# Query up-projection of two latent-attention layers: plain and turning columns loaded in separate slabs

**Profile.** The page is one execution under the profiler, slowest core; times in us unless marked ns, Lnnn a source line. Parts: engine busy times, 40 slices in busy tenths (PEclk is TensorE's granted clock), DMA queues, the critical chain, the costliest instruction groups (busy, mean ns, idle before and its releaser), DMA issues. The chain is left out here.

```text
span 1275.3 us, 21693 instructions
## 1 busy us (share of the span) xinstructions
PE 1246.7 (98%) x8820; PEld 1149.0 (90%) x8820; DVE 815.4 (64%) x1119; ACT 616.2 (48%) x836; POOL 86.4 (7%) x73
## 2 busy tenths in 40 slices
PE   8999999999999999999999999999999989999997
PEld 7999999989998999999998889999999978999996
DVE  5665556687866655556798755545459986645554
ACT  5444436474536443445744654444465364544443
POOL 0000001100000000001432000000014210000000
PEclk9999999999999999999999999999999999999999
DMA  9566656563335555656535056655644334565560
GB/s 284 191 208 196 192 162 165 161 199 100 100 119 196 188 194 180 197 174 182 166 108 166 23 176 200 197 179 184 189 135 149 91 132 149 165 198 174 188 197 34
DMA packets 181461, 209.95 MB, mean 165 GB/s; under 512 B 32536, under 2 KB 158096, under 8 KB 181264
## 3 DMA queue, kind: packets, MB, share of 16 engines
q1 hardware_dynamic: 180944, 208.52, 52.4%
q10 hardware_dynamic: 448, 0.46, 0.2%
HBM read 207.92 MB, written 1.05 MB: 164 GB/s over the span
## 5 line engine op out<-in xcount | busy, mean ns | idle before, releaser
L1354 DVE TENSOR_TENSOR w_lo<-raw,w_hi 128x2048 fp32r<-128x2048 f32 (+2 forms) x198 | 441.7, 2234 | 273.1 <-ACT w_hi L999 272.5
L999 ACT ACTIVATE w_hi<-raw 128x2048 fp32r<-128x2048 f32 (+2 forms) x198 | 367.5, 1860 | 235.2 <-PE bank L1884 215.7
L1884 PE MATMUL bank<-n_hi,w_hi 128*128 128x256 f32 (+1 forms) x1600 | 455.6, 285 | 2.7 <-DVE w_lo L1354 2.7
L1884 PE MATMUL bank<-n_hi,w_lo 128*128 128x256 f32 (+1 forms) x1600 | 452.5, 283 | 0.0
L1884 PE MATMUL bank<-n_lo,w_hi 128*128 128x256 f32 (+1 forms) x1600 | 452.5, 283 | 0.0
L1884 PEld LDWEIGHTS bank<-n_hi,w_hi 128*128 128x128 f32 (+1 forms) x1600 | 305.1, 191 | 6.9 <-DVE w_lo L1354 3.8
L1884 PEld LDWEIGHTS bank<-n_lo,w_hi 128*128 128x128 f32 (+1 forms) x1600 | 305.2, 191 | 2.3 <-issue 0.5
L1884 PEld LDWEIGHTS bank<-n_hi,w_lo 128*128 128x128 f32 (+1 forms) x1600 | 305.1, 191 | 0.0
L1884 PE MATMUL bank<-w_hi,hid_hi 128*128 128x512 f32 (+1 forms) x472 | 182.7, 387 | 1.3 <-DVE hid_lo L1427 1.1
L1884 PE MATMUL bank<-w_lo,hid_hi 128*128 128x512 f32 (+1 forms) x472 | 180.7, 383 | 0.0
L1884 PE MATMUL bank<-w_hi,hid_lo 128*128 128x512 f32 (+1 forms) x472 | 180.2, 382 | 0.0
(11 more groups left out here) (257 smaller groups left out, 1523.4 us busy)
## 6 DMA issues: line engine op xcount, KB each, us to landing
raw<-in_w_ff_dram SPq DMA_DIRECT2D x64, 1024.0 KB, 5.2
raw<-in_w_in_dram SPq DMA_DIRECT2D x31, 1024.0 KB, 5.4
raw<-in_ffn_down_dram SPq DMA_DIRECT2D x22, 1024.0 KB, 4.9
raw<-in_ffn_up_dram SPq DMA_DIRECT2D x21, 1024.0 KB, 5.3
raw<-in_ffn_gate_dram SPq DMA_DIRECT2D x20, 1024.0 KB, 5.3
raw<-in_w_out_dram SPq DMA_DIRECT2D x12, 1024.0 KB, 5.0
raw<-in_w_uq_dram SPq DMA_DIRECT2D x8, 576.0 KB, 4.2
raw<-in_w_in_dram SPq DMA_DIRECT2D x12, 256.0 KB, 4.1
```

The source lines that it names most:

```text
L999: nc.scalar.activation(w_hi[:, s % SPLIT, c0:n], raw[:, s % RING, c0:n], ACT.Copy).then_inc(hi_ready, 1)
L1354: V.tensor_tensor(w_lo[:, s % SPLIT, c0:n], raw[:, s % RING, c0:n], w_hi[:, s % SPLIT, c0:n].bitcast(f32), ALU.subtract).then_inc(lo_ready, 1)
L1884: mm = MM(out, stat(k, a), mov(k, b), start=(first and k == 0 and n == 0), stop=(last and k == K - 1 and n == 2), skip_group_check=True)
```

**Old kernel.**

| what | value |
|---|---|
| median of 3 runs | 1277.55 us (1276.83 to 1277.84) |
| the profiled execution's own time | 1277.09 us |
| its span | 1275.3 us |
| TensorE matmul busy in the span | 1246.7 us (98%), 8820 instructions |
| VectorE busy | 815.4 us (64%), 1119 instructions |
| ScalarE busy | 616.2 us (48%), 836 instructions |
| GpSimd busy | 86.4 us (7%), 73 instructions |
| 1010 to 1060 us, layer 2: TensorE, VectorE, ScalarE busy | 46.65, 41.76, 26.96 us |
| granted TensorE clock | 0.999 |
| load of one query up-projection slab | 1 issue, 576 KB, 4.2 us to landing |

**Reference program.**

```python
def mla_attention(q_nope, q_rope, k_nope, k_rope, v):
    scale = (MLA_NOPE + MLA_ROPE) ** -0.5
    ...
        s = jnp.einsum('bqhd,bkhd->bhqk', qn, k_nope) + jnp.einsum('bqhd,bkd->bhqk', qr, k_rope)
        s = s.astype(jnp.float32) * scale
        ...
        p = jax.nn.softmax(jnp.where(causal, s, neg), axis=-1).astype(v.dtype)
        return jnp.einsum('bhqk,bkhd->bqhd', p, v)
```

**Modification.** The columns of the up-projection weights are loaded in another grouping: slab 0 holds the 32 turning columns of all 8 heads, slabs 1 and 2 the 64 plain columns of four heads each. One rotation turns all heads' queries. The plain and the turning part of a score are separate products of 64 rows each that add up in one bank; the turning one has the key copied into two of four places and zeros in the others, since two heads share 64 rows. The query's root, with the factor of the score, is now a scale per token in the instruction that masks a score and takes its maximum.

```diff
-CONST2 = [("decay", 1024), ("cos_i", 256), ("sin_i", 256), ("cos_m", 256), ("sin_m", 256)]
+CONST2 = [("decay", 1024), ("cos_i", 256), ("sin_i", 256)]
...
     n = len(order) // 2
-    upper, lower = (order[::2], order[1::2]) if a in ("swa", "dsa") else (order[:n], order[n:])
+    upper, lower = (order[::2], order[1::2]) if a in ("swa", "dsa", "mla") else (order[:n], order[n:])
...
-    return [(g,) for g in range(n)] if a == "mla" else [(g, g + 1) for g in range(0, n, 2)]
+    return [(g, g + 1) for g in range(0, n, 2)]
...
-        qm = region(0, 8, T)
+        qN, qR = region(0, 4, T), region(1024, 2, T)
-        kfull = region(4096, 8, T)
+        kN = region(4096, 4, T)
-        krR = region(7312, 1, T)
+        krR = region(5632, 2, T)
+        krx = work[:, 4:6, :]
...
-              ("topk", l, 1, 0, 4), ("topk", l, 1, 4, 8), ("proj", l, "rg"), ("uq", l, 1), ("rope", l, "uq0"),
-              ("retv", l), ("rope", l, "uq1"), ("uq", l, 2), ("uq", l, 3), ("s", l, "dsa", 0, 0),
+              ("topk", l, 1, 0, 4), ("topk", l, 1, 4, 8), ("proj", l, "rg"), ("uq", l, 1),
+              ("retv", l), ("rope", l, "uq"), ("uq", l, 2), ("s", l, "dsa", 0, 0),
...
-            return qm[0:MLA_Q, h, tok], kfull[0:MLA_Q, h, :]
+            r = slice(64 * (h % 2), 64 * (h % 2) + 64)
+            return qN[r, h // 2, tok], kN[r, h // 2, :]
+        def turned_operands(l, t, h):
+            m = h // 4
+            r = slice(64 * (h % 2), 64 * (h % 2) + 64)
+            return qR[r, m, t * P:t * P + P], krR[r, h // 2 % 2, :]
...
-                src = A["w_uq_2"][key[1] - 1].rearrange("(k p) c -> p k c", p=P)[:, :, 192 * key[2]:192 * key[2] + 192]
+                src = A["w_uq_2"][key[1] - 1].rearrange("(k p) (h c) -> k p h c", p=P, c=MLA_Q)
+                dst = raw[:, slot, 0:6 * 256].rearrange("p (k c) -> p k c", k=6)
+                for k in range(6):
+                    if key[2] == 0:
+                        turned = dst[:, k, :].rearrange("p (m o j c) -> p m o j c", m=2, o=2, j=2)
+                        for m in range(2):
+                            for odd in range(2):
+                                sp.dma_start(turned[:, m, odd], src[k, :, 4 * m + odd:4 * m + 4:2, HD:MLA_Q]).then_inc(raw_ready[slot], 16)
+                    else:
+                        heads = slice(4 * key[2] - 4, 4 * key[2])
+                        sp.dma_start(dst[:, k, :].rearrange("p (h c) -> p h c", c=HD), src[k, :, heads, 0:HD]).then_inc(raw_ready[slot], 16)
+                return
...
-                if st[0] == "rows":
-                    pool.wait_ge(r_ready, RN[st] + 1)
-                    scaled(st[1], "q", (con("cos_m"), con("sin_m")), rstd[:, 1, :])
-                    nc.gpsimd.tensor_copy(kfull[64:96, :, :], krR[64:96, 0, :].unsqueeze(1).to_broadcast([32, 8, T])).then_inc(kr_done, 1)
+                    nc.gpsimd.memset(krx, 0.0).then_inc(kr_zero, 1)
...
-                        nc.scalar.activation(xs1[0:64, 0, :], pb[0:64, 0:T], ACT.Copy)
-                        nc.scalar.activation(xs1[64:96, 0, :], pb[96:128, 0:T], ACT.Copy)
+                        for r in range(0, P, 32):
+                            nc.scalar.activation(krx[r:r + 32, r // 32 % 2, :], pb[96:128, 0:T], ACT.Copy)
-                    nc.scalar.activation(xs[0:MLA_Q, buf, :], pb[0:MLA_Q, :], ACT.Copy, scale=MLA_Q ** -0.5).then_inc(freed(st), 1)
+                    to = qN[:, 2 * n - 2:2 * n, :] if n else halves(xs[:, XSC[(l, "uq")][1], :])
+                    nc.scalar.activation(to, halves(pb[:, :]), ACT.Copy).then_inc(freed(st), 1)
...
-                        for i in range(2):
-                            r = slice(64 * i, 64 * i + 64)
-                            last = V.tensor_tensor(kfull[0:64, 4 * n + i:4 * n + 4:2, :], halves(pb[r, :]),
-                                                   rstd[r, 2:3, :].to_broadcast([64, 2, T]), ALU.mult)
+                        V.tensor_tensor(kN[:, 2 * n:2 * n + 2, :], halves(pb[:, :]), rstd[:, 2:3, :].to_broadcast([P, 2, T]), ALU.mult)\
+                            .then_inc(freed(st + (n,)), 1)
-                        ins = V.tensor_tensor_reduce(out=probs[:, buf, c], in0=pb[:, c], in1=mask_of(a, t), scale=-1.0, scalar=3e38,
+                        ins = V.tensor_tensor_reduce(out=probs[:, buf, c], in0=pb[:, c], in1=mask_of(a, t),
+                                                     scale=qscale[:, t:t + 1] if a == "mla" else -1.0, scalar=3e38,
+                    link(V.tensor_scalar(qscale[:, :], rcol[:, 0, 0, :], -MLA_Q ** -0.5, None, ALU.mult))
...
-                    for i in range(2):
-                        mm = features(pb[0:MLA_Q, i * T:i * T + T], s, 192, i * MLA_Q, MLA_Q, K=6, xn=on)
+                    for m in range(2):
+                        mm = features(pb[:, m * T:m * T + T], s, 256, m * P, P, K=6, xn=on)
-                            mm = MM(pb[:, i * nk:i * nk + nk], q_, k_[:, 0:nk], start=True, stop=True, skip_group_check=True)
+                            mm = MM(pb[:, i * nk:i * nk + nk], q_, k_[:, 0:nk], start=(a != "mla" or i == 0), stop=(a != "mla"), skip_group_check=True)
+                    for i in range(n if a == "mla" else 0):
+                        for pb, heads, full in sides:
+                            q_, k_ = turned_operands(l, t, heads[i])
+                            mm = MM(pb[:, i * nk:i * nk + nk], q_, k_[:, 0:nk], start=False, stop=True, skip_group_check=True)
-                    for n in range(2):
-                        for t in range(NT):
-                            mm = MM(pb[:, n * T + t * P:n * T + t * P + P], ones[:, :], rank_diag[:, n, t, :], start=True, stop=True)
+                    for t in range(NT):
+                        mm = MM(pb[:, t * P:t * P + P], ones[:, :], rank_diag[:, t, :], start=True, stop=True)
```

More of the change, by code:

```diff
@@ L50 @@
 NGAIN = _at
-CONST1 = [("ident", 128), ("perm64", 128), ("perm32", 128), ("perm96", 128), ("inv64", 1), ("blk", 8),
+CONST1 = [("ident", 128), ("perm64", 128), ("perm32", 128), ("inv64", 1), ("blk", 8),
           ("causal", 256), ("cmp_vis", 256), ("cos_a", 256), ("sin_a", 256), ("band", 256), ("cmp_mask", 256)]
-CONST2 = [("decay", 1024), ("cos_i", 256), ("sin_i", 256), ("cos_m", 256), ("sin_m", 256)]
+CONST2 = [("decay", 1024), ("cos_i", 256), ("sin_i", 256)]
 def columns(table):
@@ L91, in constants @@
     put("perm32", perm(16))
-    put("perm96", perm(16, 64))
     def inv(half):
@@ L114, in constants @@
     put("sin_i", np.sin(angles(16, rows)))
-    turned = (rows >= 64)[:, None]
-    put("cos_m", np.where(turned, np.cos(angles(16, rows)), 1.0))
-    put("sin_m", np.where(turned, np.sin(angles(16, rows)), 0.0))
     gamma = np.log1p(-np.exp2(-5.0 - np.arange(4)))
@@ L152, in schedule @@
               ("score", l, 0), ("idx", l, 0), ("sums", l, 1), ("idx", l, 1), ("idx", l, 2),
-              ("idx", l, 3), ("proj", l, "ckv"), ("proj", l, "aq"), ("score", l, 1), ("tables", l, "96"),
+              ("idx", l, 3), ("proj", l, "ckv"), ("proj", l, "aq"), ("score", l, 1),
               ("topk", l, 0, 0, 8), ("idx", l, 4), ("idx", l, 5), ("proj", l, "rk"), ("idx", l, 6),
@@ L157, in schedule @@
               ("uq", l, 0), ("ret", l, 0), ("ret", l, 1), ("ret", l, 2), ("ret", l, 3),
-              ("topk", l, 1, 0, 4), ("topk", l, 1, 4, 8), ("proj", l, "rg"), ("uq", l, 1), ("rope", l, "uq0"),
-              ("retv", l), ("rope", l, "uq1"), ("uq", l, 2), ("uq", l, 3), ("s", l, "dsa", 0, 0),
+              ("topk", l, 1, 0, 4), ("topk", l, 1, 4, 8), ("proj", l, "rg"), ("uq", l, 1),
+              ("retv", l), ("rope", l, "uq"), ("uq", l, 2), ("s", l, "dsa", 0, 0),
               ("s", l, "dsa", 0, 1), ("retn", l), ("s", l, "dsa", 1, 0), ("s", l, "dsa", 1, 1), ("ukv", l),
-              ("t", l, "dsa", 0, 0), ("t", l, "dsa", 0, 1), ("rety", l), ("rope", l, "uq2"), ("ukvv", l),
-              ("rope", l, "uq3"), ("t", l, "dsa", 1, 0), ("pv", l, "dsa", 0, 0), ("pv", l, "dsa", 0, 1), ("o", l, "dsa", 0),
-              ("t", l, "dsa", 1, 1), ("krope", l), ("s", l, "mla", 0, 0), ("s", l, "mla", 0, 1), ("s", l, "mla", 1, 0),
+              ("t", l, "dsa", 0, 0), ("t", l, "dsa", 0, 1), ("rety", l), ("ukvv", l),
+              ("t", l, "dsa", 1, 0), ("pv", l, "dsa", 0, 0), ("pv", l, "dsa", 0, 1), ("o", l, "dsa", 0),
+              ("t", l, "dsa", 1, 1), ("s", l, "mla", 0, 0), ("s", l, "mla", 0, 1), ("s", l, "mla", 1, 0),
               ("s", l, "mla", 1, 1), ("t", l, "mla", 0, 0), ("pv", l, "dsa", 1, 0), ("pv", l, "dsa", 1, 1), ("o", l, "dsa", 1),
@@ L181, in groups @@
     order = list(range(HEADS[a]))
-    if a == "mla":
-        return [order[g:g + per] for g in range(0, HEADS[a], per)]
     n = len(order) // 2
-    upper, lower = (order[::2], order[1::2]) if a in ("swa", "dsa") else (order[:n], order[n:])
+    upper, lower = (order[::2], order[1::2]) if a in ("swa", "dsa", "mla") else (order[:n], order[n:])
     return [half[g:g + per] for g in range(0, n, per) for half in (upper, lower)]
@@ L281, in two_blocks @@
```

(75 more changed lines are left out.)

**Predicted.** The prediction took TensorE, busy for 98% of the span, to bound the kernel. Its terms summed to minus 5.1 us per layer, 10.2 for two, perhaps 0.2 less for a hiccup, giving 1267.5 us, range 1262.5 to 1273.5.

**After the run.** About level: a run takes 0.46% less time than it did.

| what | before | after |
|---|---|---|
| median | 1277.84 us (1276.83 to 1278.91, 5 runs) | 1272.08 us (1270.21 to 1272.87, 5 runs) |
| ratio to before | | 0.9954, 95% interval 0.9940 to 0.9968 |
| the profiled execution's own time, its span | 1277.09, 1275.3 us | 1271.51, 1269.7 us |
| TensorE matmul busy | 1246.7 us | 1239.0 us |
| VectorE, ScalarE, GpSimd busy | 815.4, 616.2, 86.4 us | 801.6, 616.7, 66.3 us |

What follows compares the result with a forecast made beforehand.

Steps and rivals of the forecast that it cites:

- the 36 matmuls of the fourth slab: Query up-projection: three of four 4.23 us slabs stay, with 128 instead of 96 features each; minus 4.0 us per layer.
- a hiccup: Allowance on the whole gain, which was expected to arrive nearly whole: perhaps 0.2 us less.
- fourth slab, and the first rotation of the rest: Per layer on TensorE: one up-projection slab gone, minus 4.0 us, and one 512-column rotation gone, 0.86 us.
- two further rotations: Four 512-column rotations of 0.86 us each become one per layer; these are two of the three removed.
- the key's rotation on 512 columns: The key's rotation grows from 256 to 512 columns, adding 0.43 us per layer.
- half of the root's spreading: Half of the work spreading the query's root goes, minus 0.4 us per layer.
- latent attention's scores: Each head's score becomes two products of 64 rows: 7.4 us against 5.9, plus 1.5 per layer.
- all of layer 2, with small terms: Sum of all removed and added terms per layer: minus 5.1 us, 10.2 for two layers.
- the small pieces of the load: Regrouped first slab's 24 transfers of 128-byte pieces delay later slabs, starving TensorE over 6 us per layer: 1281 us, chance 0.05.

**Why the prediction was right in direction and short in size.**

The forecast was 1267.5 us, with a range of 1262.5 to 1273.5; the time is 1272.08 us. The direction and the range held; the gain is 5.8 us where the forecast had 10.0, a sum of 10.2 less 0.2.

**Main cause of the gain: TensorE's matmuls.** TensorE was busy for 98% of the span, and the forecast took the 36 matmuls of the fourth slab, which the query's up-projection no longer has, as time saved, 4.0 us a layer. That step held. With one of the three remaining slabs' 36 matmuls done twice, so that TensorE had four slabs' worth again, layer 2 took 112.16 us against 107.83, plus 4.33, and the kernel's median was 1278.71 us (1277.2 to 1277.6 us in its two runs with the clock at 0.998) against the 1277.2 of the kernel before. VectorE (13.8 us less busy than before the change) and GpSimd (20.1 us less) are as light in that kernel as in the changed one, and it has no gain left.

**Main cause of the shortfall: TensorE's granted clock, which the forecast left out.** It said that the gain would arrive nearly whole, with 0.2 us lost to a hiccup. This is the step that failed. The two rotations that went had stood between the sparse attention's scores and the latent attention's, where ScalarE is the limit. Without them TensorE runs up against ScalarE and stands still for 2.47 us in one piece, where it had idled for 1.61 and 0.45 us with work between. Around the end of that wait the granted clock mostly goes to 0.50 of full, 1.2 GHz, for 3.4 us or 6.8 us. One such stretch of 3.4 us costs 1.6 us (8.42 us between the same two lines instead of 6.83), and each of the changed kernel's two profiles holds 10 us at half clock, about 5 us of time by that price. In one of them all of it lies in the attention of the two layers, in the other a third lies near the start of the kernel. The mean clock of ten runs of the changed kernel is 0.993 to 0.997, that of 26 runs of the kernel before 0.997 to 0.999. With 1.4 us of the wait filled by matmuls done a second time, and nothing else changed, the wait was 1.11 us, the clock 0.998 or 0.999 in five of five runs and the time 1266.7 us. So the clock took back about 5 us (1272.1 less 1266.7 is 5.4), and at full clock the change is worth 1277.2 less 1266.7, 10.5 us, close to the forecast's sum of 10.2.

The Trainium skill, "TensorE: Matmul & The Clock Gate", section "What's actually happening", describes this gate as having two levels only, half rate when the engine has been idle and full rate when it has been busy. The traces agree: every fall here reads 0.50, and putting work into the idle time took the falls away. What they add is that the fall, around the end of a wait of 2.47 us, mostly runs on while the engine is at work again.

**The rest of the sum, at full clock.** These are differences of layer 2 between the kernel before and the one with the wait filled, read from start to start: the layer goes from 951.30 to 1063.38 us in the one and from 946.80 to 1053.04 in the other. The scores' row is the stretch from the first score to the end of the attention with its waits on VectorE and ScalarE taken off, 16.50 less 1.09 us before and 16.80 less 1.21 after.

| term, us a layer | forecast | measured |
|---|---|---|
| fourth slab, and the first rotation of the rest | -4.0 - 0.86 | -4.92 |
| two further rotations | -1.72 | -1.32 |
| the key's rotation on 512 columns | +0.43 | +0.43 |
| half of the root's spreading | -0.4 | -0.39 |
| latent attention's scores | +1.5 | +0.18 |
| all of layer 2, with small terms | -5.1 | -5.84 |

- Scores were mis-sized. Each head's score is now two products of 64 rows instead of one of 96. The forecast added durations, 0.71 and 1.13 us for eight records of 64 rows, and these hold the tail in which the next ones already run. By their starts, at full clock, 16 records of 128 columns take 0.90 to 0.99 us and 8 of 256 take 0.86, or 0.11 us each. A record of 96 rows and 256 columns took 0.22 before:

```profile
1053.75 1.89 PE L2200 MATMUL bank<-scr 96*128 96x256 f32 x8
1055.48 0.60 PE L2208 MATMUL bank<-cst,probs 128*128 128x128 f32 x4
```

  So a score in two 64-row products costs almost what one 96-row product did. The Trainium skill, "TensorEngine Tiling (Array Packing)", section "Key Properties", says that different tiles can load weights and multiply in parallel. The starts here agree, 0.11 against 0.22 us a record where the row halves alternate. Without the turned half of the scores the kernel took 1269.04 us, 2.6 us less than the changed kernel on the same chip where the forecast's sizes give 7.4, though at a lower clock, which hides part of the difference.
- The two rotations gave 1.32 of 1.72 us; the other 0.4 is the longer wait, 2.47 us where there were 1.61 and 0.45.
- In layer 1 the gain is 4.87 us at full clock, 1.0 less than in layer 2. The forecast did not have this term, and most of it is one wait: ScalarE makes four copies of 0.38 us for the turning key where it made two, at a place in layer 1 where TensorE waits for it, 0.80 us.
- The mis-sized scores, 1.3 us a layer too dear, cancelled what the forecast lacked at full clock. The sum was right there partly by luck.

**The rival, the small pieces of the load,** was that 24 issues, 14 to 21 us long, would starve TensorE. They took 13.2 us, and with one transfer a slab the kernel took 1271.4 us, within the changed kernel's scatter. ScalarE, which makes the slab's high part, did wait 3.1 to 3.2 us for it in each layer, and with one transfer it did not; TensorE had no wait on it in either kernel, so the slabs still came early enough.

**The wait was there to be taken away.** With the high part of one output slab, 1.9 us of ScalarE, made behind the evictions that TensorE waits for instead of ahead of them, the wait fell to 0.67 us, the clock rose to 0.997 to 0.999, and the kernel took 1263.61 us: 8.5 us less than the changed kernel, of which 3.6 is the wait itself (1.8 in each layer) and the rest, by difference, the clock.

What stays open: the falls away from this wait. The first profile of the changed kernel has one from 33.7 us, behind a wait of 1.85 us on VectorE at 32 us, and the kernel with one slab's matmuls done twice has one from 32.8 us behind 1.79 us. The second profile of the changed kernel has 2.17 us there and no fall, and the kernel before 1.69 us and none. The kernel with one transfer a slab falls for 6.8 us at 290 us. Three of the 26 runs of the kernel before are at 0.997 and 1278.3 to 1278.7 us, which may be one such fall each. Whether these falls belong to the change was not tried.

**What to carry to other kernels.**

When matmuls are taken out of a kernel that TensorE bounds, look at what they stood between: if another engine has no gap there, the saved time turns into one longer wait, and the granted clock can fall around it and take back more than the wait itself (5.4 us of clock here, against 0.4 us a layer of added wait). Read the mean granted clock of every run before a shortfall is explained by instructions, and test it by putting idle work into the wait or by moving the other engine's unhurried work behind what is waited for. Price matmuls by the distance between starts, never by durations of short groups, above all where row halves alternate.

**What the runs showed of the hardware.**

- Five profiles of kernels that leave the wait as the change made it hold ten waits of TensorE of 2.44 to 2.48 us. At eight of them the granted clock fell to 0.50, beginning between 0.4 us before the wait's end and 1.8 us after it. The five falls that began up to 0.6 us after the end or earlier lasted 6.8 us, the three later ones 3.4 us. With 1.11 us left of the wait no run of five shows a mean clock under 0.998.
- A wait of 1.21 to 1.23 us that ends 7 to 8 us further on was followed by a fall of 3.4 us in three profiles, beginning 2.1 to 2.3 us after it, one of them in the kernel whose first wait was only 0.67 us.
- The clock's scatter is worth more than many a change: 1268.8 us at a mean of 0.997 against 1273.3 at 0.993, the same kernel.
- Issues of 32 KB transfers in 128-byte pieces took 0.47 us at the median, less than the 0.67 of 256 KB transfers in 256-byte pieces before; the 24 of a slab run one after another, over 13.2 us.
